# Column tile 1 requested behind tile 0, the norms spread over the steps, and the convolution put behind all gate units

### What does this kernel compute?

```python
u = rmsnorm(x) @ w_mix_in                    # 1024 -> 2560: b_a, c_a, v_a, glu_v, glu_g
y_a = b_a * causal_dwconv3(c_a * v_a)
z = causal_dwconv31(glu_v * sigmoid(glu_g)) + conv_b_b
y_b = silu(layernorm(z))                     # over 512 channels
x = x + rmsnorm(concat([y_a, y_b]) @ w_mix_out)
mem_n = rmsnorm(mem)                         # 256 tokens, 4 heads of 256
p = softmax((h @ w_q) @ (mem_n @ w_k).T / 16)
x = x + rmsnorm((p @ (mem_n @ w_v)) @ w_o)
x = x + rmsnorm((silu(h @ w_gate) * (h @ w_up)) @ w_down)
```

### What does the change do?

Tile 1 is asked for right behind tile 0 (and not after the second slice of `winc`), its squares and sums come between the work on tile 0, and the c units run tile by tile. The last b unit and the second `kv` unit move ahead of the convolution; `wqT` and `wo` are loaded into bytes that are free sooner (the load of `wqT` waited for three convolution units). Of the four norms, norm 0 stays ahead of the steps; norms 1 to 3 are done in steps 2, 4 and 9 (statistics two or three steps ahead), 2 and 3 on ScalarE. Four B units come before step 0 and four in it. FFN weights load in later steps, two at a time.

```diff
-        CVO = [(0, 0), (0, 1), (0, 2), (1, 0), (1, 1), (1, 2), (0, 3), (1, 3)]
-        CVO += [(q, c) for q in range(2, NQ) for c in range(4)]
+        CVO = [(q, c) for q in range(NQ) for c in range(4)]
-        RAFTER = {(0, 2): 1, (0, 3): 2, (2, 1): 3, (3, 1): 4, (4, 1): 5}
+        RAFTER = {(0, 1): 1, (1, 1): 2, (2, 0): 3, (3, 0): 4, (4, 0): 5}
-              ("g", 7), ("g", 8), ("hzp",), ("g", 9), ("g", 10), ("g", 11), ("b", 1), ("g", 12), ("g", 13),
-              ("g", 14), ("g", 15), ("b", 2), ("kv", 1)]
+              ("g", 7), ("g", 8), ("hzp",), ("g", 9), ("g", 10), ("b", 1), ("g", 11), ("g", 12), ("g", 13), ("g", 14),
+              ("kv", 1), ("g", 15), ("b", 2), ("b", 3)]
+        NSTEP = {2: 1, 4: 2, 9: 3}
+        STATS = {0: 1, 2: 2, 6: 3}
+        NBIAS = {1: 1, 3: 2, 7: 3}
...
# TensorE, behind the gate units
-            b_unit(3)
             for dc in range(8):
-                if dc == 1:
-                    n_t(0, 0)
-                    n_t(0, 1)
                 a_mm(dc)
-            n_t(1, 0)
-            n_t(1, 1)
+            n_t(0, 0)
+            n_t(0, 1)
+            for rc in range(4):
+                b_mm(rc)
             for s in range(19):
+                if s == 2:
+                    outproj(s)
...
-                if s in (0, 1):
-                    n_t(s + 2, 0)
-                    n_t(s + 2, 1)
-                if s in (1, 2):
-                    for rc in range(4 * (s - 1), 4 * s):
+                if s == 0:
+                    for rc in range(4, 8):
                         b_mm(rc)
+                if s in NSTEP:
+                    n_t(NSTEP[s], 0)
...
# ScalarE
+            def norm(n):
+                q.wait_ge(d_nb, n + 1)
+                for r in range(4 * n, 4 * n + 4):
+                    e.activation(out=zc[:, r, :], in_=zc[:, r, :], func=AF.Identity, scale=lns[:, 128 + r:129 + r],
+                                 bias=lns[:, 144 + r:145 + r]).then_inc(a_ln, 1)
...
# VectorE
-            h_cols(0, 0, 8)
+            h_cols(0, 0, 4)
+            add_squares(1, 1)
+            h_cols(0, 4, 6)
+            add_squares(1, 2)
+            add_squares(1, 3)
+            h_cols(0, 6, 8)
+            add_squares(1, 4)
             cv_mul(0, 0)
+            add_squares(1, 5)
...
# GpSimd
+            q.wait_ge(p_kv, 16)
+            e.dma_start(out=wqT[:], in_=wq_d).then_inc(l_wq, 16)
+            q.wait_ge(p_glu, 2 * len(GI))
+            e.dma_start(out=wo[:], in_=wo_d).then_inc(l_wo, 16)
             q.wait_ge(p_conv, 3)
-            e.dma_start(out=wqT[:], in_=wq_d).then_inc(l_wq, 16)
-            q.wait_ge(p_conv, 8)
             e.dma_start(out=w_out[:], in_=wout_d).then_inc(l_wout, 16)
-            e.dma_start(out=wo[:], in_=wo_d).then_inc(l_wo, 16)
-            for n in range(4):
-                ln_rstd(n)
-            q.wait_ge(p_b, 8)
-            GUL = {s: [s - 1] for s in range(1, 12)}
-            GUL.update({12: [11, 15], 13: [12, 16], 14: [13], 15: [17], 16: [14, 18]})
+            ln_rstd(0)
+            GUL = {1: [0], 2: [1], 3: [2], 4: [3], 10: [4, 5], 11: [6, 7], 12: [8, 9]}
+            GUL.update({13: [10, 11], 14: [15, 12], 15: [16, 13], 16: [17, 14, 18]})
...
# SyncE
             columns(0)
             e.dma_start(out=sm[:], in_=small_d).then_inc(l_sm, 16)
             e.dma_start(out=idf[:], in_=id_d).then_inc(l_id, 16)
+            columns(1)
             q.wait_ge(l_wc[1], 16)
-            columns(1)
             columns(2)
```

More of the change, by code:

```diff
@@ L113, in build_program @@
         wkv = buf("wkv", [128, 8, D], BF16, 126976)
-        zp = buf("zp", [128, NG, TW], BF16, 126976)
-        wo = buf("wo", [128, 8, D], BF16, 126976)
+        zp = buf("zp", [128, NG, TW], BF16, 0)
+        wqT = buf("wqT", [128, 8, D], BF16, 126976)
         wing = buf("wing", [128, 8, D], BF16, 143616)
-        zc = buf("zc", [128, P, 512], BF16, 143616)
+        zc = buf("zc", [128, P, 512], BF16, 16640)
+        wo = buf("wo", [128, 8, D], BF16, 143616)
         cvx = buf("cvx", [128, 4, (2 + P) * TW], BF16, 160000)
@@ L128, in build_program @@
         idf = buf("idf", [128, 128], F32, 200704)
-        cb = buf("cb_s", [128, 512], F32, 204800)
+        cb = buf("cb_s", [128, 512], F32, 42112)
         VT = buf("VT", [128, 8, NMEM], BF16, 206848)
-        wqT = buf("wqT", [128, 8, D], BF16, 77824)
-        Bm = buf("Bm", [128, 8, D], BF16, 77824)
+        Bm = buf("Bm", [128, 8, D], BF16, 110592)
         Am = buf("Am", [128, 8, D], BF16, 94208)
-        w_out = buf("w_out_s", [128, 8, D], BF16, 110592)
+        w_out = buf("w_out_s", [128, 8, D], BF16, 77824)
         xs = buf("xs", [128, 4, D], F32, 126976)
@@ L208, in build_program @@
             "d_c", "d_ac", "d_h", "d_cv", "d_z", "d_wc", "d_cat", "d_ya"))
-        d_conv, d_st, d_ag, d_nb, d_ln, d_am, d_bm = (sem(n) for n in (
-            "d_conv", "d_st", "d_ag", "d_nb", "d_ln", "d_am", "d_bm"))
+        d_conv, d_st, d_ag, d_nb, d_ln, d_am, d_bm, a_ln = (sem(n) for n in (
+            "d_conv", "d_st", "d_ag", "d_nb", "d_ln", "d_am", "d_bm", "a_ln"))
         d_t, d_x, d_ha, d_max, d_rec, d_p, d_pT, d_h3, d_a = (sem(n) for n in (
             "d_t", "d_x", "d_ha", "d_max", "d_rec", "d_p", "d_pT", "d_h3", "d_a"))
-        C_ONES, C_POW, C_EPS, C_IDENT, C_HH, C_MASK, C_G2, C_ZPH, C_ZP0 = range(1, 10)
+        C_ONES, C_POW, C_EPS, C_IDENT, C_HH, C_MASK, C_G2, C_ZPH, C_ZP0, C_ZP1 = range(1, 11)
         def order(names):
             return {n: i + 1 for i, n in enumerate(names)}
-        CVO = [(0, 0), (0, 1), (0, 2), (1, 0), (1, 1), (1, 2), (0, 3), (1, 3)]
-        CVO += [(q, c) for q in range(2, NQ) for c in range(4)]
+        CVO = [(q, c) for q in range(NQ) for c in range(4)]
         CI = order(CVO)
-        RAFTER = {(0, 2): 1, (0, 3): 2, (2, 1): 3, (3, 1): 4, (4, 1): 5}
+        RAFTER = {(0, 1): 1, (1, 1): 2, (2, 0): 3, (3, 0): 4, (4, 0): 5}
         GS = [("g", 0), ("g", 1), ("g", 2), ("hz",), ("g", 3), ("g", 4), ("kv", 0), ("g", 5), ("g", 6), ("b", 0),
-              ("g", 7), ("g", 8), ("hzp",), ("g", 9), ("g", 10), ("g", 11), ("b", 1), ("g", 12), ("g", 13),
-              ("g", 14), ("g", 15), ("b", 2), ("kv", 1)]
+              ("g", 7), ("g", 8), ("hzp",), ("g", 9), ("g", 10), ("b", 1), ("g", 11), ("g", 12), ("g", 13), ("g", 14),
+              ("kv", 1), ("g", 15), ("b", 2), ("b", 3)]
         GI = order([n for n in GS if n[0] in ("g", "hz")])
@@ L244, in build_program @@
         OUTO, RS, TO, DXO = [], [], [("R", q) for q in range(6)], []
-        TO += [("z", k) for k in range(8)] + [("n", 0, 0), ("n", 0, 1), ("n", 1, 0), ("n", 1, 1)]
+        TO += [("z", k) for k in range(8)] + [("n", 0, 0), ("n", 0, 1)]
+        NSTEP = {2: 1, 4: 2, 9: 3}
+        STATS = {0: 1, 2: 2, 6: 3}
+        NBIAS = {1: 1, 3: 2, 7: 3}
+        BMD, BMA = [0, 1, 3, 5], [2, 4, 6, 7]
         for s in STEPS:
@@ L266, in build_program @@
                 TO.append(("f", s - 5))
-            if s in (0, 1):
-                TO += [("n", s + 2, 0), ("n", s + 2, 1)]
+            if s in NSTEP:
+                TO.append(("n", NSTEP[s], 0))
             if 0 <= s - 3 < NB:
                 TO.append(("p", s - 3))
+            if s in NSTEP:
+                TO.append(("n", NSTEP[s], 1))
         OUTO += list(range(2 * NB, 3 * NB))
@@ L290, in build_program @@
                 PO.append(n)
-        PO += [("conv", k) for k in range(8)] + [("b", 3, 0), ("b", 3, 1)] + [("A", dc) for dc in range(8)]
+        PO += [("conv", k) for k in range(8)] + [("A", dc) for dc in range(8)] + [("B", rc) for rc in range(4)]
         for s in range(19):
             PO.append(("p", s) if s < NB else ("gu", 0, s - NB))
-            if s in (1, 2):
-                PO += [("B", 4 * (s - 1) + k) for k in range(4)]
+            if s == 0:
+                PO += [("B", rc) for rc in range(4, 8)]
             if 0 <= s - 2 < NB:
@@ L369, in am_done @@
         def am_done(dc):
-            return (d_am, (dc - 3) // 2) if dc in (5, 7) else (a_am, (1, 2, 3, 4, 5, 0, 6, 0)[dc])
-        LAST = 3 * NB - 1
+            return (d_am, 1) if dc == 5 else (a_am, dc + 1 if dc < 5 else dc)
         def gu_loaded(j):
             return l_gu[j % (NJ // 2)], 16 * (j // (NJ // 2) + 1)
+        LAST = 3 * NB - 1
         def qn(q):
@@ L521, in b_unit @@
                     held[p] = ((d_ya, 2 * c + h + 1), (d_ya, 2 * c + h + 1))
+                    if (c, h) == (3, 0):
+                        z_t(0)
             def z_t(k):
@@ L530, in conv @@
                 q.wait_ge(a_zt, k + 1)
-                q.wait_ge(d_c, C_ZP0)
+                q.wait_ge(d_c, C_ZP1 if k else C_ZP0)
                 for gg in range(8):
@@ L546, in block @@
                     c, r = 2 * h + i // 4, 4 * n + i % 4
-                    q.wait_ge(d_ln, r + 1)
+                    q.wait_ge(*((d_ln, r + 1) if n < 2 else (a_ln, r - 7)))
                     return zc[:, r, c * 128:(c + 1) * 128]
@@ L591, in b_mm @@
                 i.then_inc(p_B, 1)
```

(183 more changed lines are left out.)

2 lines of the change are left out of this document (1 added, 1 removed).

### Where does the old version spend its time?

One profiled execution on the slowest core, in us unless ns is written; L12 is line 12 of the kernel. 1 busy time (PEld: TensorE's weight loads), 2 busy tenths in 40 slices (PEclk: granted clock), 3 DMA queues, 4 the chain that ended last, 5 costly groups with the idle time before them and its releaser, 6 DMA issues.

```text
span 903.6 us, 12724 instructions; the slowest of 8 cores (896.5 to 903.6 us)
## 1 busy us (share of the span) xinstructions
PE 850.9 (94%) x4508; PEld 413.4 (46%) x4508; DVE 412.1 (46%) x537; ACT 285.8 (32%) x524; POOL 122.2 (14%) x237
## 2 busy tenths in 40 slices
PE   3698999998779999999999999999999999999997
PEld 1344454476434444444444444444444444444443
DVE  3467555848556877777522322233221322221113
ACT  2344311232556665555612201122011220111111
POOL 0045100001122432233110000000000000000000
PEclk9799999999999999999999999999999999999999
DMA  8939622009955445564999212122222122210011
GB/s 149 267 110 156 109 42 56 12 1 156 189 133 168 127 124 155 140 140 87 183 200 207 82 60 102 61 41 65 58 87 77 48 59 59 78 63 1 1 48 70
DMA packets 38286, 89.72 MB, mean 99 GB/s; under 512 B 17456, under 2 KB 19408, under 8 KB 37456
## 3 DMA queue, kind: packets, MB, share of 16 engines
q0 software_dynamic: 6912, 33.82, 23.3%
q1 hardware_dynamic: 31312, 55.09, 18.9%
HBM read 102.75 MB, written 16.81 MB: 132 GB/s over the span
## 4 chain that ended last, share of the span: by engine, by line
PE 80%; DMA 5%; DVE 4%; issue 4%; ACT 4%; POOL 3%; DVEq 0%; SPq 0%; POOLq 0%; ACTq 0%
PE pp L437 79%; DMA wqT<-w_qT 2%; DMA xTs<-xT 1%; DVE hT L975 1%; PE pp L444 1%; DMA winc<-w_inc 1%; POOL st L1296 1%; ACT junk L824 1%; ACT pb L867 1%; DVE mx L1257 1%; POOL acc L1308 0%; ACT h2T L849 0%; DVE tm L978 0%; DVE acc L978 0%; DVE xr L975 0%
## 5 line engine op out<-in xcount | busy, mean ns | idle before, releaser
L437 PE MATMUL pp<-h3a,wgu 128*128 128x512 bf16 x704 | 152.9, 379 | 0.0
L437 PE MATMUL pp<-wd,actb 128*128 128x512 bf16 x704 | 152.6, 379 | 0.0
L437 PE MATMUL pp<-h3b,wgu 128*128 128x512 bf16 x704 | 152.3, 379 | 0.0
L978 DVE TENSOR_TENSOR actb<-pp,sg 128x512 bf16<-128x512 f32 x88 | 60.8, 691 | 196.4 <-PE pp L437 196.0
L877 ACT ACTIVATE sg<-pp 128x512 f32<-128x512 f32 x88 | 52.5, 597 | 218.4 <-PE pp L437 216.7
L978 DVE TENSOR_TENSOR tm<-pp,G 128x1024 f32<-128x1024 f32 (+1 forms) x49 | 58.9, 1202 | 134.3 <-ACT sgb L824 114.4
L437 PEld LDWEIGHTS pp<-wd,actb 128*128 128x128 bf16 x704 | 69.0, 98 | 83.0
L437 PEld LDWEIGHTS pp<-h3b,wgu 128*128 128x128 bf16 x704 | 68.8, 98 | 83.1
L437 PEld LDWEIGHTS pp<-h3a,wgu 128*128 128x128 bf16 x704 | 68.7, 98 | 82.4
L1291 POOL TENSOR_SCALAR st<-st 128x1 f32<-128x1 f32 x79 | 19.0, 240 | 547.2 <-ACT sgb L824 228.9
L437 PE MATMUL pp<-hT,winc 128*128 128x416 bf16 x320 | 66.5, 370 | 9.1 <-DVE hT L975 8.8
(11 more groups left out here) (121 smaller groups left out, 814.2 us busy)
## 6 DMA issues: line engine op xcount, KB each, us to landing
xr<-x SPq DMA_DIRECT2D x36, 512.0 KB, 5.7
wgu<-w_gu POOLq DMA_DIRECT2D x22, 512.0 KB, 5.5
out<-xr SPq DMA_DIRECT2D x15, 512.0 KB, 2.9
xTs<-xT SPq DMA_DIRECT2D x17, 416.0 KB, 7.7
wd<-w_dn POOLq DMA_DIRECT2D x11, 512.0 KB, 19.0
xs<-x SPq DMA_DIRECT2D x8, 512.0 KB, 7.0
x<-xr SPq DMA_DIRECT2D x8, 512.0 KB, 2.6
x<-xs SPq DMA_DIRECT2D x8, 512.0 KB, 5.9
```

Source lines behind the costliest of these rows:

```text
L437: return e.matmul(out, lhsT=lhsT, rhs=rhs, start=k == 0, stop=k == n - 1)
L978: return e.tensor_tensor(out=out, in0=in0, in1=in1, op=op)
```

### How long did it take before?

| what | value |
|---|---|
| time, median of 3 runs | 905.46 us (904.44 to 907.68) |
| profiled execution, its time | 905.15 us |
| span of its slowest core (7) | 903.6 us |
| spans of the eight cores | 896.5 to 903.6 us |
| TensorE (PE) busy | 850.9 us, 94% of the span |
| VectorE / ScalarE / GpSimd busy | 412.1 / 285.8 / 122.2 us |
| matmuls on the chain that ended last (PE) | 80% |

### Faster or slower?

Change in run time: +1.5%.

The changed kernel took 920.07 us (median of 4 runs, 917.21 to 920.63) against 905.69 us before: a ratio of 1.0148, 95% interval 1.0132 to 1.0165, so slower by some 14 us. The profiled execution took 920.63 us with a span of 919.1 us on core 3.

The account below looks back on a forecast made before the run. TensorE was taken to bound the kernel, so gains could come only where it stood idle (12.1 and 18.7 us). Sum: 905.5 - 2 (column stage) - 10 (12 back less 2 of gaps) = about 893 us; range 885 to 902.

Parts of the forecast that it names:

- its transfer now shares the DMA engines with the first projection weights: Column stage: the price of asking for tile 1 early, expected to start the first unit some 3 us later.
- A gain of about 2 us net: Column stage: shorter waits for tile 1's squares and normalised columns, less the later first unit, gain about 2 us.
- the head: The column stage at the kernel's start, where TensorE stood idle 12.1 us; forecast gain about 2 us net.
- About 12 back: Gate units' end to fourth block step: of 18.7 us idle and some 4 us of low clock, about 12 recovered.
- the middle: The stretch from the end of the gate units to the fourth block step; about 12 us back, less 2 us.
- Less 2 us of gaps that the norms inside the steps open: Block steps: later norms fit into slack on ScalarE and VectorE, costing only 2 us of new gaps.
- The strongest way to the other side: First weights and columns delayed 10 us, several steps stalled 1 to 2 us, ending near 909 us; slower given 0.08.

### Why was the prediction wrong?

The forecast was 893 us, in a range of 885 to 902 us, and 0.84 for faster; it came out at 920.07 us, slower by 1.48%. It bounded the kernel rightly (TensorE, with 12.1 us idle in the column stage and 18.7 us behind the gate units) and named the direction of most parts, but it missed what the new order of work does to a transfer that it had not looked at: on the slowest core TensorE waited 19.9 us for the memory tile.

**The main cause: the memory tile is asked for behind the gate weights.** The new order of squares lets GpSimd finish the sum of tile 3 at 53.9 us rather than 64.5 us, and it asks for the gate weights right behind. SyncE may ask for the memory tile when the columns of tile 2 are done, which moved only from 59.6 to 55.0 us. So the order flipped: from 5 us ahead to 1.1 us behind. And 13.4 us after the memory tile's request GpSimd asks for another 3.8 MB. The pieces then took 12 to 41 us, in place of 3 to 8 us, and on the slow cores TensorE stood 7.6 to 19.9 us for the tile's sum. Shown from both sides: with only the loads that follow the gate weights held until the memory tile had landed, the wait fell to 1.3 us at most on all eight cores, and the cores at a granted clock of 0.98 and above (undisturbed, below) took 893.6 to 896.0 us; so it takes both the gate weights ahead and the 3.8 MB behind. And the kernel before, with nothing changed but this one request put beside the gate weights, took 925.71 us against 906.02 us, a ratio of 1.0215 (1.0196 to 1.0233). With the whole first stage put back the wait was 1.8 us at most, as before, and undisturbed cores took what they did before (899.2 to 905.0 us).

The prediction spoke of transfers that share the DMA engines, but only of tile 1 with the first projection weights ("its transfer now shares the DMA engines with the first projection weights"). That step held: on the slowest cores the first unit began at 20.25 us in place of 17.21 us, the 3 us it gave. The step that failed is that it stopped there: it put no wait for the last column tile, the memory, into the sum and gave no reason, and that wait measured 7.6 to 19.9 us on five of the eight cores.

**"A gain of about 2 us net" in the head** was mis-sized. Where the memory tile came in time, the first gate unit began 5.7 to 10.0 us earlier than on the same core before; on core 0 it was 9.6 us (90.16 against 99.73 us). Of these, counted from 13 us on, 5.2 us are idle time (9.29 against 14.45 us), and 4.4 us came from the same 333 matmuls, which took 67.87 us in place of 72.28 us at a granted clock of 0.96 in place of 0.90. The prediction held that the change could only win where TensorE stood idle, and left that clock out. With tile 1 asked for late again, undisturbed cores that had no wait for the memory tile took 902.3 to 905.5 us in place of 893.5 to 895.0 us; in the new order the early request is worth some 9 us.

**"About 12 back" in the middle** held: 5.5 us up to block 0's output projection and 8.65 us from there to block 4's, of which 1.8 us are transposes that moved to later steps; a wait of 3.98 us for a norm's silu is already taken off. TensorE's idle time in the two stretches fell from 18.7 to 8.2 us.

**"Less 2 us of gaps that the norms inside the steps open"** is the term of the sum that was worst sized: the stretch from block 4's output projection to the FFN took 15.5 us more (186.70 against 171.22 us). Of these 10.7 us are idle time (11.17 against 0.44 us), 1.8 us the transposes that moved in (four sets, 0.45 us from start to start), and about 3 us the rest; the granted clock there was 0.98 against 1.00. The prediction argued from ScalarE's busy time, 107.80 of 207.87 us, and busy time says nothing of order: the silu stood behind the exponentials of the same step and held one of two transpose banks. With the silu and its transposes turned ahead on top of the held loads, the stretch from block 0's output projection to the FFN was 8.4 us shorter than with the held loads alone, no wait for the silu was left, and the one execution in which every core was undisturbed took 889.41 us, against 905.75 to 906.62 us for the kernel before. The Trainium skill gives a load of ScalarE's tables 1,283 ns (ScalarE: Activation LUTs, What ACT_TABLE_LOAD costs); the trace agrees, 1.28 us. The same section adds a drain of about 1,380 ns, which this trace does not show: the silu began 1.29 us after its load had begun. The changed kernel has 18 such loads in place of 8, which the forecast left out as well.

**The strongest way to the other side** was said to be a delay of the first weights and columns of 10 us plus stalls of 1 to 2 us in several steps, 909 us. Stalls there were, of 3.98 and 6.62 us in two steps, but the delay was at the other end of the column stage. Had the memory tile come in time on every core, the same kernel would have been at about 896.5 us by estimate (the 895.0 us of the slowest core without the wait, and the 1.5 us between span and time), inside the range. That would have been luck in part: the head gave some 8 us more than forecast, and the norms in the steps cost some 12 us more.

### What carries over to other kernels?

When a change lets one engine reach its requests sooner, list all requests of all queues in order of time, before and after, and look for pairs that swap: the one with a consumer soon should not come in behind large loads that nobody needs yet, least of all with small packets. Judge work moved into a loop by what it holds (a bank, a place in an engine's fixed order) and who wants that next, not by the engine's busy share. When cores that run the same program split into two groups, the difference between a good and a bad core of one execution is the quickest way to the cause.

### What did the runs show of the hardware that was not expected?

The same 1.05 MB took 3 to 8 us where it was asked for ahead of the 2 MB of gate weights, 13 to 18 us behind them, and 12 to 41 us when another 3.8 MB were asked for 13.4 us later.

Which cores lost went by pairs. Three profiled executions had long waits for the memory tile: the changed kernel, the same with tile 1 asked for late, and the kernel before with this one request moved. In 11 of their 12 pairs at least one core waited 7.6 us or more, and in each of the 11 the core that had asked earlier, counted from its own start, waited less or not at all. What the two cores of a pair share was not tried. On cores that lost, SyncE's four requests themselves mostly took longer (2.5 to 3.6 us, against 2.2 to 2.5 us on cores without a wait, in the changed kernel and in the kernel before with this request moved). Why they do was not tried.

A low granted clock came by the same pairs. Five kernels made from the changed one had pairs at 0.963 or less in 23 of 24 executions, and their median times were 914 to 948 us; the kernel before had such pairs in two of 14 executions on the same two chips, the kernel before with one request moved in none of four, and the changed kernel itself in none of four. With the three loads held, core 4 had a clock of 0.81 from 100 to 200 us, with TensorE busy for 99.2 of the 100 us, while core 6 had 1.00. What brings this about, and whether the change makes it more frequent, stays open.
